# State inputs ahead of the gate columns, and one load of each high weight block for two products

**Profile.** The page is one execution under the profiler, slowest core; times in us unless marked ns, Lnnn a source line. Parts: engine busy times, 40 slices in busy tenths (PEclk is TensorE's granted clock), DMA queues, the critical chain, the costliest instruction groups (busy, mean ns, idle before and its releaser), DMA issues.

```text
span 2780.0 us, 35471 instructions
## 1 busy us (share of the span) xinstructions
PE 2239.8 (81%) x14966; PEld 1409.8 (51%) x14966; DVE 867.0 (31%) x1379; ACT 593.1 (21%) x963; POOL 181.5 (7%) x183
## 2 busy tenths in 40 slices
PE   6978676667777666677766799988999999859998
PEld 2944311222221222222122399865998899846996
DVE  5534200000000000000000177375555544474444
ACT  1411100000000000000000054302444444433443
POOL 0010000000000000000000097042000000000000
PEclk9987856665555666555566699999999999979999
DMA  6043599999999999999999935421654355132550
GB/s 235 1 170 138 236 425 425 425 425 426 425 426 425 425 425 425 425 425 426 425 425 426 385 141 186 176 84 46 273 181 170 152 189 182 65 129 96 189 180 16
DMA packets 80437, 754.26 MB, mean 271 GB/s; under 512 B 9864, under 2 KB 10025, under 8 KB 16937
## 3 DMA queue, kind: packets, MB, share of 16 engines
q1 hardware_dynamic: 77200, 748.19, 66.0%
q10 hardware_dynamic: 3160, 5.00, 0.6%
HBM read 752.11 MB, written 1.05 MB: 271 GB/s over the span
## 4 chain that ended last, share of the span: by engine, by line
PE 52%; DMA 38%; DVE 6%; ACT 1%; issue 1%; POOL 0%; DVEq 0%; POOLq 0%; ACTq 0%; SPq 0%
DMA ring<-in_w_up 19%; DMA ring<-in_w_gate 19%; PE ps L1284 18%; PE ps L1295 8%; PE ps L999 3%; PE ps L440 2%; PE ps L790 2%; PE ps L1023 2%; PE ps L1572 2%; PE ps L1916 2%; PE ps L1784 2%; PE ps L1231 1%; PE ps L1599 1%; PE ps L1008 1%; PE ps L1774 1%
## 5 line engine op out<-in xcount | busy, mean ns | idle before, releaser
L999 PE MATMUL ps<-ring,arena 128*32 128x352 f32 x3072 | 471.6, 764 | 174.3 <-DMA ring<-in_w_gate 90.9
L1284 PEld LDWEIGHTS ps<-hsplit,w 128*128 128x128 f32 x4224 | 517.6, 192 | 6.2
L1284 PE MATMUL ps<-hsplit,w 128*128 128x256 f32 x4224 | 520.3, 283 | 0.0
L999 PEld LDWEIGHTS ps<-ring,arena 128*32 128x32 f32 x3072 | 112.4, 154 | 524.5 <-DMA ring<-in_w_up 187.7
L1052 DVE TENSOR_TENSOR arena<-arena,ps 128x352 f32<-128x352 f32 x32 | 15.2, 518 | 823.8 <-ACT arena L1041 823.8
L1041 ACT ACTIVATE arena<-ps 128x352 f32<-128x352 f32 x32 | 13.1, 461 | 1157.2 <-PE ps L999 1157.2
L1295 PE MATMUL ps<-w,hidsplit 128*128 128x512 f32 x1056 | 255.3, 391 | 0.0
L1357 DVE TENSOR_TENSOR w<-ring,w 128x1024 fp32r<-128x1024 f32 x176 | 228.7, 1303 | 43.7 <-ACT w L1318 43.7
L1295 PEld LDWEIGHTS ps<-w,hidsplit 128*128 128x128 f32 x1056 | 193.0, 188 | 36.6
L999 PE MATMUL ps<-work,arena 128*32 128x352 f32 x1024 | 159.4, 773 | 48.9 <-DMA work<-in_w_gate 24.5
L1318 ACT ACTIVATE w<-ring 128x1024 fp32r<-128x1024 f32 x176 | 184.2, 1051 | 0.0
(11 more groups left out here) (381 smaller groups left out, 2259.0 us busy)
## 6 DMA issues: line engine op xcount, KB each, us to landing
ring<-in_w_gate SPq DMA_DIRECT2D x96, 1408.0 KB, 35.1
ring<-in_w_up SPq DMA_DIRECT2D x96, 1408.0 KB, 35.9
ring<-in_ffn_w SPq DMA_DIRECT2D x88, 1536.0 KB, 6.4
work<-in_w_down SPq DMA_DIRECT2D x64, 1536.0 KB, 37.2
ring<-in_w_down SPq DMA_DIRECT2D x32, 1536.0 KB, 35.8
work<-in_w_up SPq DMA_DIRECT2D x32, 1408.0 KB, 32.8
work<-in_w_gate SPq DMA_DIRECT2D x32, 1408.0 KB, 32.9
ring<-in_w_down SPq DMA_DIRECT2D x32, 1024.0 KB, 35.3
```

The costliest lines, as they stand in the source:

```text
L999: last = pe.matmul(k.ps[32 * g:32 * g + CAP, 2 * w + half, 0:FH], xe[:, kk, :], slot(k, base + n)[:, g * FG + half * FH:g * FG + (half + 1 ...
L1284: last = pe.matmul(k.ps[:, 4 + c % UNROLL % 4, w * S:(w + 1) * S], k.w13[:, b, w, i, kk, :], k.hsplit[:, j, kk, :], start=(kk == 0 and n = ...
```

**Old kernel.**

- time, median of 3 (lowest, highest): 2780.63 us (2777.97, 2782.64)
- profiled execution: its time, its span: 2781.84 us, 2780.0 us
- mean granted TensorE clock: 0.785
- TensorE matmul busy: 2239.8 us (81%)
- VectorE busy: 867.0 us (31%)
- ScalarE busy: 593.1 us (21%)
- GpSimd busy: 181.5 us (7%)
- line 1284 (gate and up products): 4224 matmuls, 18% of the chain that ended last
- line 1295 (down products): 1056 matmuls, 8% of the chain

**Computes.**

```python
def swiglu(x, w1, w3, w2):
    return (jax.nn.silu(x @ w1) * (x @ w3)) @ w2

for i in range(DEPTH_2):                       # 2
    h = layer_norm(DN_ALPHA * h + 0.5 * swiglu(h, ffn_w1[i, 0], ffn_w3[i, 0], ffn_w2[i, 0]), ...)
    if i % 2 == 0:
        proj = h @ ab_w_in[j]
        hc, gb, gc, u = jnp.split(proj, [CONV_CH, 2 * CONV_CH, 3 * CONV_CH], axis=-1)
        ya = short_conv_mixer(hc, gb, gc, conv_w[j])
        yb = s5_mixer(u, ...)                  # bu = u B;  s_t = a s_(t-1) + bu_t (complex);  y = Re(C s)
        mix = jnp.concatenate([ya, yb], axis=-1) @ ab_w_out[j]
    else:
        ...
    h = layer_norm(DN_ALPHA * h + mix, ...)
    h = layer_norm(DN_ALPHA * h + 0.5 * swiglu(h, ffn_w1[i, 1], ffn_w3[i, 1], ffn_w2[i, 1]), ...)
    ...
```

**Modification.** In the feed-forward layers one matmul takes the high weight block with the high and the low part of the input at once (512 columns, a whole bank of PSUM), and a second takes the low weight block with the high part (256 columns, added into the first half of the bank). Gate and up products have a bank each, and each signals for itself. ScalarE then copies the second half of each bank to SBUF and VectorE adds the first half to it; silu and the product with the up values read these sums. In the S5 stage `states(j + 2)` moves ahead of the gate columns of step j. The place of the S5 parameters moves by 1024 words, to make room for the sums; some semaphores that nothing used are gone.

```diff
@@ def ffn @@
+    sums = area(k, 4 * S, 2 * S, n=2)
+    rest_put, sum_put = sem("ffn_rest_put"), sem("ffn_sum_put")
+    bank = lambda c, w: 4 + 2 * (c % 2) + w
...
@@ tensor: pair @@
-                    for n, (i, j) in enumerate(((0, 0), (0, 1), (1, 0))):
-                        last = pe.matmul(k.ps[:, 4 + c % UNROLL % 4, w * S:(w + 1) * S], k.w13[:, b, w, i, kk, :],
-                                         k.hsplit[:, j, kk, :], start=(kk == 0 and n == 0), stop=(kk == DK - 1 and n == 2))
-            last.then_inc(pair_done, 1)
+                    pe.matmul(k.ps[:, bank(c, w), :], k.w13[:, b, w, 0, kk, :], k.hsplit[:, :, kk, :],
+                              start=(kk == 0), stop=False, skip_group_check=True)
+                    last = pe.matmul(k.ps[:, bank(c, w), 0:S], k.w13[:, b, w, 1, kk, :], k.hsplit[:, 0, kk, :],
+                                     start=False, stop=(kk == DK - 1), skip_group_check=True)
+                last.then_inc(pair_done, 1)
@@ scalar: chunk @@
-            act.wait_ge(pair_done, e * UNROLL + (before + c + 1))
-            act.activation(silu[:, c % 2, :], k.ps[:, 4 + c % UNROLL % 4, 0:S], ACT.Silu).then_inc(silu_put, 1)
+            for w in range(2):
+                act.wait_ge(pair_done, e * (2 * UNROLL) + (2 * (before + c) + w + 1))
+                act.activation(sums[:, w, :], k.ps[:, bank(c, w), S:2 * S], ACT.Copy).then_inc(rest_put, 1)
+            act.wait_ge(sum_put, e * (2 * UNROLL) + (2 * (before + c) + 1))
+            act.activation(silu[:, c % 2, :], sums[:, 0, :], ACT.Silu).then_inc(silu_put, 1)
@@ vector: chunk @@
+            for w in range(2):
+                dve.wait_ge(rest_put, e * (2 * UNROLL) + (2 * (before + c) + w + 1))
+                dve.tensor_tensor(sums[:, w, :], sums[:, w, :], k.ps[:, bank(c, w), 0:S], ALU.add).then_inc(sum_put, 1)
             dve.wait_ge(silu_put, e * UNROLL + (before + c + 1))
-            dve.tensor_tensor(hidden[:, c % 2, :], silu[:, c % 2, :], k.ps[:, 4 + c % UNROLL % 4, S:2 * S],
-                              ALU.mult).then_inc(hidden_put, 1)
+            dve.wait_ge(sum_put, e * (2 * UNROLL) + (2 * (before + c) + 2))
+            dve.tensor_tensor(hidden[:, c % 2, :], silu[:, c % 2, :], sums[:, 1, :], ALU.mult).then_inc(hidden_put, 1)
@@ class Phases @@
-        self.par = area(k, 1024, 1024)
+        self.par = area(k, 2048, 1024)
@@ conv_s5, tensor @@
         for j in range(8):
+            if j < 6:
+                pe.wait_ge(q["v_parts"], 4 * (j + 1))
+                states(j + 2)
             for _ in range(2 if j % 2 == 0 else 1):
                 column(at)
                 at += 1
-            if j < 6:
-                pe.wait_ge(q["v_parts"], 4 * (j + 1))
-                states(j + 2)
             outputs(j)
```

More of the change, by code:

```diff
@@ L267, in filters @@
     x_loaded, fixed_loaded, tables_loaded = sem("x_loaded"), sem("fixed_loaded"), sem("tables_loaded")
-    ones_set, square_sum, root, normed = sem("ones_set"), sem("ms_ready"), sem("ms_root"), sem("normed")
-    turned, sin_arg, sin_done = sem("turned"), sem("sin_arg"), sem("sin_done")
+    square_sum, root, normed = sem("ms_ready"), sem("ms_root"), sem("normed")
+    sin_arg, sin_done = sem("sin_arg"), sem("sin_done")
     layer_done, taps_ready, taps_put = sem("layer_done"), sem("taps_ready"), sem("taps_put")
-    abs_done, l1_done, l1_inverse = sem("abs_done"), sem("l1_done"), sem("l1_inverse")
+    abs_done, l1_done = sem("abs_done"), sem("l1_done")
     freq_ready, freq_put, hT_put, hT_bank = sem("freq_ready"), sem("freq_put"), sem("hT_put"), sem("hT_bank")
@@ L807, in routing @@
     slots_ready, slots_turned, pick_ready, weight_ready = sem("slots_ready"), sem("slots_turned"), sem("pick_ready"), sem("weight_ready")
-    weight_turned, weight_put, xin_done, xin_put = sem("weight_turned"), sem("weight_put"), sem("xin_done"), sem("xin_put")
+    weight_turned, xin_done, xin_put = sem("weight_turned"), sem("xin_done"), sem("xin_put")
     router_loaded = sem("router_loaded")
```

**Effect.** Change in run time: -0.97%.

The changed kernel takes 2755.4 us (median of 4 runs, 2754.27 to 2756.59), the kernel before 2781.64 us on the same chip; the ratio is 0.9903, with a 95% interval of 0.9889 to 0.9916. The forecast was 2752 us, 2744 to 2764 us.

The account below looks back on a forecast made before the run. TensorE was taken to bound the feed-forward layers, and the state loop once VectorE's wait for state inputs goes. 2780.6 us less 15 us in the layers and 14 us in the loop gave 2752 us, range 2744 to 2764 us.

Parts of the forecast that it names:

- The direction and the size of the total: Whole kernel: from 2780.6 to 2752 us; chance 0.93 of faster by over 0.2%, 0.04 of slower by over 0.2%.
- Only the wide product gives the layers' gain: Feed-forward layers: added copies and additions, some 0.4 us each, lie beside TensorE; even 1.5 us more leaves some 4 us.
- The price of a wide (512 columns) and a narrow product (256 columns), 229 + 120 ns: Feed-forward gate and up products: sixteen pairs take 5.58 us, 0.17 us less a chunk, 15 us over 4 layers x 22 chunks.
- Two steps of the loop would fall to 18.3 us: S5 state loop: two steps fall from 23.8 to 18.3 us as VectorE's 7.46 us wait goes and TensorE limits next.
- The middle two of four pairs of steps would gain in full, 5.5 us each, the first and the last in part: S5 state loop: two pairs save some 5.5 us each, first and last less for gates and short last steps; 14 us in all.

**Why the prediction was right, and which terms were off.**

**The direction and the size of the total hold.** Both parts act where they were said to. With the state inputs moved alone the kernel took 2768.9 us against 2782.1 us; with the wide product alone it took 2770.0 us; the whole change took 2755.4 us against 2781.6 us. In the traces (spans of 2780.0 and 2753.2 us) the four feed-forward layers shrink from 185.6 to 183.0 us each (10.6 us), the loop of the S5 stage from 84.6 to 69.7 us (15.0 us, 1817.35 to 1901.98 before, 1814.28 to 1883.95 after), and all the rest by 1.2 us. The main cause of the gain in the loop is that VectorE no longer waits for state inputs that stood behind gate columns: over two steps its wait fell from 7.46 to 0.59 us. The main cause in the layers is 1408 matmuls fewer, with their weight loads, on an engine that never waits there.

**Only the wide product gives the layers' gain: held.** The wide product is the one matmul that takes a high weight block with both parts of the input. The forecast was that the copies and additions added with it lie beside TensorE. With the wide product cut in two again, and banks, copies and additions kept, a chunk of a layer (128 hidden channels) took 8.50 us, as before the change, and the kernel 2765.5 us; the state part alone gave 2768.9 us, and the intervals of the two ratios overlap. In the changed kernel the low half of the hidden values is ready 3.27 us after the products that it needs, 0.3 us later than before, and 4.95 us ahead of its reader.

**The price of a wide (512 columns) and a narrow product (256 columns), 229 + 120 ns: too low.** This is the term of the layers that was mis-sized. It took the price of a matmul from rows in which matmuls of one width follow each other. In alternation a pair takes 352 ns and not 349: 5.64 us for a chunk's sixteen, 0.11 us less than before and not the 0.17 us forecast. Over 88 chunks, with the ends of the layers, that is 10.6 us and not 15 us. It isn't the two places from which the wide product reads: with both parts laid side by side the chunk stayed at 8.39 us. It is the order: with the eight wide products of a block first and the eight narrow ones behind them, the chunk fell to 8.31 us, which is 347 ns a pair. Why the alternation costs some 5 ns a pair was not tried further. The Trainium skill, "TensorE: Matmul & The Clock Gate", section "Back-to-back issue gap", says that the spacing of a stream of weight loads and matmuls is set by both of them. No run here separates the share of the loads; the traces show that the same loads and matmuls in another order are spaced otherwise, 347 ns a pair and not 352. By the section's formula for the gap of an isolated matmul, N / 2.4 + 2.5 ns, an estimate is 109 and 216 ns; the measured 120 and 229 ns decide here.

**Two steps of the loop would fall to 18.3 us: they fell further, to 16.9 us.** The forecast named TensorE as the next limit, which holds: in these two steps it now waits only 0.26 us in front of one group of outputs. The size was off. The forecast took 8.31 us for two columns of the input projection from the kernel before. That row held a slow TensorE. These are the outputs of step 3 in the kernel before, with TensorE's wait ahead of them, and VectorE's wait for the state inputs that TensorE makes in step 4:

```profile
1860.22 3.63 PE L1593 MATMUL ps<-work,arena 128*32 128x256 f32 x16 [4.10 <-POOL work L1748]
...
1873.44 2.48 DVE L1697 TENSOR_TENSOR work<-ps,ring 128x512 f32<-128x512 f32 x4 [3.34 <-PE ps L1582]
```

Here is the granted clock, in the stretches of the outputs of step 1, after the same wait of 4.10 us, of the two columns behind them, and of the whole loop before (columns: stretch; its length; busy us and instructions of TensorE, its weight loads, VectorE, ScalarE and GpSimd; granted clock; share and rate of the DMA engines):

```profile
1836.43:1840.00 3.57, 3.56 (x17) 1.31 (x17) 3.57 (x3) 0.00 (x0) 3.18 (x2) 0.50 0.01 2
1840.00:1848.30 8.30, 8.30 (x34) 6.80 (x32) 2.11 (x4) 0.39 (x1) 2.88 (x2) 0.86 0.00 0
...
1817.35:1901.98 84.63, 71.76 (x368) 50.02 (x368) 64.11 (x82) 5.94 (x14) 42.92 (x29) 0.90 0.16 55
```

The same view after, of steps 2 and 3, of steps 4 and 5, and of the whole loop:

```profile
1831.20:1848.13 16.93, 16.67 (x99) 12.24 (x97) 16.27 (x21) 1.15 (x3) 12.15 (x9) 1.00 0.27 94
1848.13:1868.81 20.68, 18.01 (x99) 12.55 (x97) 20.47 (x26) 1.15 (x3) 12.56 (x9) 0.94 0.13 52
...
1814.28:1883.95 69.67, 66.22 (x368) 48.15 (x368) 64.06 (x82) 5.92 (x14) 42.98 (x29) 0.98 0.18 66
```

Before, TensorE waited 4.10 us for GpSimd's products, which need VectorE's, ahead of the outputs of steps 1, 3 and 5. Twice it came out of this wait at the lower level of its clock, 0.50 (1.2 GHz), the third time at 0.58: after the first wait the outputs took 3.63 us instead of 1.92 us and the two columns behind them 8.31 us instead of 7.17 us. Once VectorE is ahead, that wait goes, and in steps 2 and 3 the clock stays at 1.00 (2.4 GHz). The 6.86 us that these two steps gained are the wait, 4.10 us, and the clock, 1.71 us in the outputs and 1.14 us in the columns (2.85 us), to within 0.1 us. VectorE's wait fell by the same 6.87 us, from 7.46 to 0.59 us: these are two views of one gain and do not add. The Trainium skill, "TensorE: Matmul & The Clock Gate", section "HAM oscillation — how this bites in real kernels", describes the same pattern, bursts of matmuls that each start slow after a wait. The trace of the kernel before agrees: after its three waits of 4.1 us the outputs ran at 0.50, 0.50 and 0.58.

**The middle two of four pairs of steps would gain in full, 5.5 us each, the first and the last in part: wrong in its split, and right in its sum by luck.** The gains were 5.7, 6.9, 2.7 and -0.35 us, 15.0 us where 14 were forecast. The forecast did not put a gate in the third pair. That pair gained 4.1 us less than the second because VectorE works on a gate there, 4.2 us from 1850.88 to 1855.06. Before, this work lay in VectorE's idle time (its wait for the state inputs is 3.34 us there and 7.46 us in the pair ahead); now it lies on the path, and TensorE waits 2.41 us in front of the outputs of step 5. The last pair has no state inputs to move, and its two columns took 7.53 us behind that wait, at a clock of 0.95, against 7.17 us before.

**Part of the closeness is luck.** Within the loop, pairs that gained more than said made up for the two that gained less. The layers gave 4 us less than said and the loop 1 us more, and the time came out 3 us above the forecast, within its range.

**What to carry to other kernels.**

On an in-order engine that feeds another, put the short work that the other waits for ahead of the long work that nobody waits for. To price it, do not add up rows of the first engine that follow a wait of its own: when the wait goes, the low TensorE clock behind it may go too (4.10 us of wait and 2.85 us of clock here, where the rows at the low clock gave a forecast of 5.5 us for 6.9 us). Merging two matmuls of 256 columns that share a weight block leaves 512 columns to stream: it gave 7.5 ns for each matmul gone in this kernel (10.6 us over 1408), where such a matmul costs 120 ns. Price it from a stream with the same sequence of widths, and try the merged ones in a row: the layers were 6.1 us shorter so, though the kernel's median did not show it. When a wait is filled, look at what else lived in it: a gate's work on VectorE was free before, and cost most of one pair's gain after.

**What was not expected of the hardware.**

- Alternating 512 and 256 columns costs TensorE 352 ns a pair, the same in rows of eight 347 ns (a chunk of 8.39 us against 8.31 us), with as many weight loads in both.
- After a wait of only 2.41 us TensorE's outputs took 3.20 us against 1.92 us, at a granted clock of 0.58 (1865.68 to 1868.80). With only the state inputs moved, they took 2.59 us at 0.72 after a wait of 2.40 us.
- VectorE's product of two SBUF operands of 256 columns took 1.49 us while GpSimd multiplied, and 0.42 us when GpSimd was idle (line 1692, at 1850.88 and at 1884.86). The products of 512 columns with one operand in PSUM (`turn_back`) took 2.48 us for four beside GpSimd (1842.75), and 4.88 us for eight at the start of the stage (1806.33), where GpSimd was idle for the first 2.66 us of them. So a gate costs the loop about twice what it costs behind it, 4.18 us (1850.88 to 1855.06) against 2.23 us (1884.86 to 1887.09). That GpSimd is the cause was not tried by a run of its own:

```profile
1850.44 3.06 POOL L1758 TENSOR_TENSOR work<-work,ring 128x512 f32<-128x512 f32 x2 [1.94 <-DVE work L1719]
1850.88 1.49 DVE L1692 TENSOR_TENSOR work<-work 128x256 f32<-128x256 f32 x1
...
1884.86 0.42 DVE L1692 TENSOR_TENSOR work<-work 128x256 f32<-128x256 f32 x1
```
